# An up projection by seven half products instead of eight, in an eight-core decoder trunk

**Trace summary.** One profiled execution on the slowest core, in us unless ns is written; L12 is line 12 of the kernel. 1 busy time (PEld: TensorE's weight loads), 2 busy tenths in 40 slices (PEclk: granted clock), 3 DMA queues, 4 the chain that ended last, 5 costly groups with the idle time before them and its releaser, 6 DMA issues.

```text
span 3053.6 us, 57461 instructions; the slowest of 8 cores (3041.0 to 3053.6 us)
## 1 busy us (share of the span) xinstructions
PE 2992.6 (98%) x20747; PEld 1944.0 (64%) x20747; DVE 1766.5 (58%) x3719; ACT 863.8 (28%) x1692; POOL 529.2 (17%) x751
## 2 busy tenths in 40 slices
PE   7899999999999999999999999999999999999997
PEld 4566665666666666666666666666666666666664
DVE  3475437656565656646545753565656565665656
ACT  4132123212121213306541412231212131331465
POOL 0130141100000000006322302301010000001531
PEclk9999999999999999999999999999999999999998
DMA  8644625544444444453356357345444544444443
GB/s 193 141 78 85 107 49 100 97 76 75 76 76 76 76 76 72 73 82 65 62 103 131 61 92 112 66 84 98 74 81 75 83 80 78 70 78 79 70 70 126
DMA packets 122565, 263.19 MB, mean 86 GB/s; under 512 B 36272, under 2 KB 64432, under 8 KB 122288
## 3 DMA queue, kind: packets, MB, share of 16 engines
q0 software_dynamic: 74112, 213.48, 42.0%
q1 hardware_dynamic: 43152, 39.06, 4.8%
q10 hardware_dynamic: 5024, 6.98, 0.9%
HBM read 449.11 MB, written 15.97 MB: 152 GB/s over the span
## 4 chain that ended last, share of the span: by engine, by line
PE 93%; DVE 2%; DMA 2%; ACT 1%; issue 1%; SPq 0%; DVEq 0%; POOL 0%; ACTq 0%; POOLq 0%
PE ps L403 85%; PE ps L598 6%; PE ps L504 2%; DMA wb<-w_up 1%; DMA h<-xT 1%; DVE xa L1135 0%; DVE xb L1135 0%; DMA wb<-w_in 0%; DVE h L1229 0%; SPq L1468 0%; DMA xb<-U 0%; DVE U L1057 0%; ACT L724 0%; ACT U L780 0%; DVE h L1128 0%
## 5 line engine op out<-in xcount | busy, mean ns | idle before, releaser
L403 PE MATMUL ps<-xa,wb 128*128 128x364 bf16 (+6 forms) x8736 | 1336.9, 315 | 25.4 <-DMA wb<-w_in 15.3
L403 PE MATMUL ps<-xb,wb 128*128 128x364 bf16 (+6 forms) x8736 | 1311.0, 312 | 2.1 <-DMA wb<-w_up 1.3
L403 PEld LDWEIGHTS ps<-xa,wb 128*128 128x128 bf16 x8736 | 852.8, 98 | 497.8 <-issue 36.0
L403 PEld LDWEIGHTS ps<-xb,wb 128*128 128x128 bf16 x8736 | 852.5, 98 | 450.0 <-issue 5.6
L1176 DVE SCALAR_TENSOR_TENSOR U<-ps,cstt,U 128x348 f32<-128x348 f32 (+3 forms) x1056 | 610.2, 578 | 227.5 <-ACT U L844 138.8
L844 ACT ACTIVATE U<-ps,cstt 128x364 f32<-128x364 f32 (+2 forms) x528 | 292.4, 554 | 1249.8 <-PE ps L403 1249.8
L1128 DVE TENSOR_TENSOR h<-ps,h 128x364 f32<-128x364 f32 (+4 forms) x672 | 349.7, 523 | 418.7 <-PE ps L403 273.2
L1340 POOL DMA_DIRECT2D wb<-w_up x176 | 93.6, 532 | 1042.7 <-PE ps L403 1042.7
L1409 POOL TENSOR_TENSOR U<-U 128x364 f32<-128x364 f32 (+4 forms) x231 | 198.8, 862 | 272.5 <-ACT U L826 247.9
L826 ACT ACTIVATE U<-h 128x364 bf16<-128x364 f32 (+4 forms) x270 | 133.8, 496 | 264.6 <-DVE h L1128 210.0
L1169 DVE COPY ps<-ps 128x2 f32<-128x2 f32 x296 | 49.9, 169 | 223.7 <-ACT U L844 223.6
(11 more groups left out here) (130 smaller groups left out, 1402.3 us busy)
## 6 DMA issues: line engine op xcount, KB each, us to landing
wb<-w_up POOLq DMA_DIRECT2D x176, 512.0 KB, 5.2
wb<-w_in POOLq DMA_DIRECT2D x68, 512.0 KB, 7.1
wb<-w_down POOLq DMA_DIRECT2D x64, 448.0 KB, 5.3
wb<-w_out POOLq DMA_DIRECT2D x32, 512.0 KB, 5.5
wb<-w_down POOLq DMA_DIRECT2D x32, 512.0 KB, 5.5
wb<-ple_gate POOLq DMA_DIRECT2D x32, 512.0 KB, 5.1
h<-xT SPq DMA_DIRECT2D x8, 728.0 KB, 13.1
yT<-h SPq DMA_DIRECT2D x8, 728.0 KB, 3.3
```

Source lines behind the costliest of these rows:

```text
L403: ins = e.matmul(out, lhsT=lhs(k), rhs=rhs(k), start=first and k == ks[0], stop=key is not None and k == ks[-1])
```

**Starting point.**

| | before |
|---|---|
| device time, median (lowest) | 3056.12 us (3054.34 us) |
| span of the profiled execution, slowest core | 3053.6 us |
| TensorE matmul busy | 2992.6 us (98%), 20,747 matmuls |
| VectorE busy | 1766.5 us (58%) |
| ScalarE busy | 863.8 us (28%) |
| GpSimd busy | 529.2 us (17%) |
| moved by DMA | 263.19 MB, mean 86 GB/s |
| share of TensorE in the chain of work that ended last | 93% |

**Task.**

```python
def trunk_layer(h, ...):
    hn = rmsnorm(h, norm_mix)
    z = hn @ w_in                       # (B, S, 4352)
    ...                                 # pooling mixer, Conformer convolution, short convolution
    h = h + concat([y_a, y_b, y_c]) @ w_out
    # gated ConvFFN
    hn = rmsnorm(h, norm_ffn)
    up = hn @ w_up                      # (B, S, 2*5632), D_MODEL = 2048
    upc, new_ffn = causal_dwconv(st_ffn, up, ffn_conv)      # depthwise, 3 taps
    h = h + (silu(upc[..., :D_FF]) * upc[..., D_FF:]) @ w_down
    # per-layer input embedding
    gate = sigmoid(rmsnorm(h, norm_ple) @ ple_gate)
    h = h + (p_i @ ple_proj) * gate
    return h, new_pool, new_conf, new_sc, new_ffn
# two layers, then a final rmsnorm
```

**Change tried.** Blocks 0 to 2 of a layer are projected as before. From block 3 on, a block's two weight rows and two halves of the input channels form a 2 x 2 matrix of 128 x 1,024 blocks, and the columns are two pairs of quarters (269 columns each in layer 0, 261 in layer 1); the 2 x 2 product is done with seven half products P1 to P7 of Strassen's kind in place of eight. VectorE makes four weight sums for each block in bf16, GpSimd and VectorE make the column sums once a layer. ScalarE copies intermediate states of the accumulating banks (`snap1`, `snap2`, `snap4`) to SBUF, VectorE adds them to P2, P4 and P7, of which P2 and P7 begin in banks of their own. Taps, SiLU and product are then done on whole rows of up to 1,072 columns in SBUF. TensorE interleaves the products of two neighbouring blocks, and the down projection comes between runs of 7 to 10 blocks.

The room for this is taken from `h`: the residual is stored to DRAM when the feed-forward part begins, the down projections of the first four groups are copied to SBUF by ScalarE and added to it there by accumulating DMAs, and it is loaded again for the last group, of 12 blocks, which VectorE adds.

```diff
-FGS = (7, 7, 7, 7, 8, 8)
-FST = (0, 7, 14, 21, 28, 36)
+FGS = (8, 8, 8, 8, 12)
+FST = (0, 8, 16, 24, 32)
+SGS = (8, 8, 8, 8, 8, 4)
+SST = (0, 8, 16, 24, 32, 40)
+PLAIN = 3
...
+WQMAX = 269
...
+        wq = lambda l: WQMAX - 8 * l
+        z0 = lambda l: W - 4 * wq(l)
...
+        wsum = lambda j, i: Hb(WSUM_O + (3 * (j % 2) + i) * 512, 1024)
+        xsum = lambda l, i, p: Ub((2 * i + p) * 4 * WQMAX, 8 * wq(l)).rearrange("p (k w) -> p k w", k=8)
+        x_quad = lambda l, k0, p, side: XT[l][:, k0:k0 + 8, z0(l) + (2 * p + side) * wq(l):z0(l) + (2 * p + side + 1) * wq(l)]
...
+            def quarter(l, j, name, out, lhs, rhs, first):
+                for c in range(2):
+                    for k in range(8):
+                        ins = e.matmul(out[:, c, 0:wq(l)], lhsT=lhs[:, 128 * k:128 * k + 128], rhs=rhs(c)[:, k, :], start=first and k == 0, stop=k == 7, skip_group_check=not first)
+                ins.then_inc(*filled.up(l, name, j))
+
+            def seven(l, js, filler):
+                A, B, E, ws, turn = {}, {}, {}, {}, [0]
+
+                def next_pair():
+                    turn[0] += 1
+                    return (0, 4, 6)[(turn[0] - 1) % 3]
+
+                def P1(j):
+                    ws[j] = [next(number) for _ in range(2)]
+                    A[j] = pair_of_banks((l, "A", j), next_pair())
+                    weights(ws[j][0])
+                    w = wb_t[:, ws[j][0] % NWB, 0:1024]
+                    quarter(l, j, "P1", A[j], w, lambda c: x_quad(l, 0, c, 0), True)
+
+                def P7(j):
+                    E[j] = pair_of_banks((l, "E", j), next_pair())
+                    p.wait_ge(*v_wsum.at(l, j, 3))
+                    p.wait_ge(*v_quad.at(l, "T3"))
+                    p.wait_ge(*g_sum.at(l, "T3"))
+                    quarter(l, j, "P7", E[j], wb_t[:, ws[j][1] % NWB, 0:1024], lambda c: x_quad(l, 0, c, 1), True)
+
+                def P6(j):
+                    p.wait_ge(*a_quad.at(l, "snap1", j))
+                    p.wait_ge(*v_wsum.at(l, j, 2))
+                    p.wait_ge(*g_sum.at(l, "T", 2, 1))
+                    quarter(l, j, "P6", A[j], wsum(j, 1), lambda c: xsum(l, 1, c), False)
+
+                def P2(j):
+                    B[j] = pair_of_banks((l, "B", j), 2)
+                    p.wait_ge(*v_wsum.at(l, j, 4))
+                    quarter(l, j, "P2", B[j], wb_t[:, ws[j][0] % NWB, 1024:2048], lambda c: x_quad(l, 8, c, 0), True)
+                    filled.note("w", ws[j][0])
+
+                def P5(j):
+                    p.wait_ge(*a_quad.at(l, "snap2", j))
+                    p.wait_ge(*v_wsum.at(l, j, 1))
+                    quarter(l, j, "P5", A[j], wsum(j, 0), lambda c: xsum(l, 0, c), False)
+
+                def P3(j):
+                    p.wait_ge(*a_quad.at(l, "snap4", j))
+                    p.wait_ge(*v_wsum.at(l, j, 4))
+                    quarter(l, j, "P3", A[j], wsum(j, 2), lambda c: x_quad(l, 8, c, 1), False)
+
+                def P4(j):
+                    p.wait_ge(*v_quad.at(l, "C22", j))
+                    p.wait_ge(*g_sum.at(l, "T", 3, 1))
+                    weights(ws[j][1])
+                    quarter(l, j, "P4", E[j], wb_t[:, ws[j][1] % NWB, 1024:2048], lambda c: xsum(l, 2, c), False)
+                    filled.note("w", ws[j][1])
+
+                for cur, prev, _ in cycles(js):
+                    if cur is not None:
+                        P1(cur)
+                    else:
+                        banks.n = next_pair()
+                        filler()
+                    if prev is not None:
+                        P3(prev)
+                    if cur is not None:
+                        P6(cur)
+                    if prev is not None:
+                        P4(prev)
+                    if cur is not None:
+                        P2(cur)
+                        P5(cur)
+                        P7(cur)
+
...
             def ffn(l):
-                for q in range(len(FGS)):
-                    js = list(range(FST[q], FST[q] + FGS[q]))
-                    if q == 0:
-                        up(l, q, js[0:2])
-                        js = js[2:]
-                    for n, j in enumerate(js):
-                        up(l, q, [j])
-                        if 0 < q < len(FGS) - 1 and n == 1:
-                            down(l, q - 1)
-                down(l, len(FGS) - 2)
-                down(l, len(FGS) - 1)
+                up(l, [0, 1])
+                for j in range(2, PLAIN):
+                    up(l, [j])
+                for js, q in runs():
+                    todo = down(l, q) if q < len(FGS) - 1 else down_last(l)
+
+                    def filler():
+                        next(todo)
+                        next(todo)
+
+                    seven(l, js, filler)
+                    for _ in todo:
+                        pass
 
...
+            def snap_1(l, j):
+                a.wait_ge(*filled.at(l, "P1", j))
+                if j - 1 >= PLAIN:
+                    a.wait_ge(*v_quad.at(l, "C11", j - 1))
+                copied_quad(l, "snap1", j, snap1(l), banks_of(l, "A", j))
+
...
+            def upper(l, j):
+                a.wait_ge(*filled.at(l, "P3", j))
+                if j - 2 >= PLAIN:
+                    a.wait_ge(*v_tap.at(l, j - 2, "state"))
+                copied_quad(l, "C12", j, quad(l, j, 0, 1), banks_of(l, "A", j))
+                quad_freed(l, "A", j, a_quad)
+
+            def tap_row(l, j, i):
+                n = W - fb(l, 0)[0]
+                if i == 0:
+                    a.wait_ge(*v_quad.at(l, "C11", j))
+                    a.wait_ge(*a_quad.at(l, "C12", j))
+                    a.wait_ge(*(v_act.at(l, j - 2) if j - 2 >= PLAIN else v_act.at(l, PLAIN - 1, 2)))
+                else:
+                    a.wait_ge(*v_quad.at(l, "C21", j))
+                    a.wait_ge(*v_quad.at(l, "C22", j))
+                    a.wait_ge(*(v_act.at(l, j - 1) if j - 1 >= PLAIN else v_act.at(l, PLAIN - 1, 2)))
+                e.activation(out=row_acc(j, i)[:, 0:n], in_=up_row(l, j, i)[:, 4:4 + n], func=AF.Identity, scale=cs("ffw", (l * FC + j) * 6 + 3 * i + 2)).then_inc(*a_tap.up(l, j, i))
+
...
+            def staged(l, q, m, b):
+                lo, hi = fb(l, b)
+                key = (l, "down", q, m, b)
+                a.wait_ge(*filled.at(*key))
+                if staged_before[q, m]:
+                    a.wait_ge(*s_acc[slot_of[q, m]].at(l, *staged_before[q, m]))
+                e.activation(out=stg(slot_of[q, m], ROW)[:, lo - fb(l, 0)[0]:hi - fb(l, 0)[0]], in_=bank_of(key)[:, 0:hi - lo], func=AF.Identity).then_inc(*a_down.up(*key))
+                banks.freed(key, a_down)
+
...
+            def weight_sums(l, j, only=(1, 3, 2, 4)):
+
...
+                for n in only:
+                    out, x, y, op, before = {1: (s1, a21, a22, ALU.add, "P5"), 3: (a21, a11, a21, ALU.subtract, None),
+                                             2: (s2, s1, a11, ALU.subtract, "P6"), 4: (s4, a12, s2, ALU.subtract, "P3")}[n]
+                    if before and j - 2 >= PLAIN:
+                        v.wait_ge(*filled.at(l, before, j - 2))
+                    if n != 1:
+                        v.wait_ge(*v_wsum.at(l, j, 2 if n == 4 else 1))
+                    e.tensor_tensor(out=out, in0=x, in1=y, op=op).then_inc(*v_wsum.up(l, j, n))
+
+            def lower(l, j, side):
+
+                snap, name = (snap4(l), "snap4") if side else (snap2(l, j), "snap2")
+                v.wait_ge(*filled.at(l, "P7" if side else "P4", j))
+                v.wait_ge(*a_quad.at(l, name, j))
+                if j - 2 >= PLAIN:
+                    v.wait_ge(*v_tap.at(l, j - 2, "state"))
+                e.tensor_tensor(out=quad(l, j, 1, side), in0=banks_of(l, "E", j), in1=snap, op=ALU.add).then_inc(*v_quad.up(l, ("C21", "C22")[side], j))
+                if not side:
+                    quad_freed(l, "E", j, v_quad)
+
...
+            def tap_row(l, j, i):
+                q = j // 8
+                lo = fb(l, 0)[0]
+                n, npr = W - lo, PE_ - lo
+                o = (l * FC + j) * 6
+                acc, up = row_acc(j, i), up_row(l, j, i)
+                v.wait_ge(*a_tap.at(l, j, i))
+                for k in (1, 0):
+                    if k == 0:
+                        v.wait_ge(*v_tap.at(l, j, i, 1))
+                    ins = e.scalar_tensor_tensor(out=acc[:, 0:npr], in0=up[:, 2 + k:2 + k + npr], scalar=cs("ffw", o + 3 * i + k), in1=acc[:, 0:npr], op0=ALU.mult, op1=ALU.add)
+                    ins.then_inc(*v_tap.up(*((l, j, i, 1) if k else (l, j, i, 0))))
...
+                for js, q in runs():
+                    for cur, prev, older in cycles(js):
+                        if prev is not None:
+                            lower(l, prev, 1)
+                        if older is not None:
+                            tap_row(l, older, 1)
+                            act_row(l, older)
+                        if cur is not None and cur + 1 in js:
```

(198 more changed lines are left out.)

173 lines of the change are left out of this document (120 added, 53 removed).

**Estimate beforehand.** The prediction took TensorE to bound the kernel where the change acts. It summed 3056 - 143 (fewer matmuls) + 45 (25 for handoffs and fills, 20 for residual and accumulations) = 2958 us, between 2915 and 3050 us.

**After the run.** Run time went up by 3.4%.

The changed kernel takes 3157.9 us (median) against 3055.2 us of the kernel before on the same chip: a ratio of 1.034, with a 95% interval of 1.032 to 1.035. It is slower by 103 us. Practically all of the loss arises in the two feed-forward parts: from the last matmuls of the output projection to the norm sums of the embedding part, layer 0 takes 1019 us against 970 us, and layer 1 takes 993 us against 940 us, by the starts of the matmuls.

The account below looks back on a forecast made before the run.

Parts of the forecast that it names:

- TensorE saves 143 us.: Up projections: seven half products cut a block from 14.5 to 12.7 us, 1.75 us x 82 blocks, some 143 us less.
- VectorE stays just under TensorE's pace, at 11.6 us a block: In each new block: bf16 weight sums at some 0.7 us each keep VectorE at 11.6 us, under TensorE's 12.7 us.
- The rival that they run at the 1.22 us: Weight sums at fp32 rate: VectorE paces blocks at 14.3 us, about 3100 us; slower by over 2% had chance 0.15.
- Hand-offs and the fill of ten pipelines cost 25 us.: Seven-product blocks: a charge of 25 us for handoffs between engines and for filling ten pipelines.
- Store and reload of the residual and the accumulations cost 20 us together.: Residual's DRAM traffic: store some 40 us beside three plain blocks of 43 us, plus accumulations; 20 us charged together.
- The forecast had the right worry: Down projection: each 536 KB accumulation may take about 5 us per 3.6 us of down, with four slots of slack.

**Why the prediction was wrong.**

It forecast 2958 us, a gain of 3%, and the kernel became 3.4% slower. The main cause is the accumulating DMA: with the same bytes stored to DRAM and not added there, the changed kernel took 3029.7 us instead of 3157.9 us. The 128 us between them are what the addition costs, and without them the kernel would have been 26 us faster than the 3055.6 us of before. Below, a series is 7 to 10 of the new blocks in a row, and a down stage is the down projection of one group of blocks, between two series; in all of them but the last of a layer, the output is copied to four staging slots and added to the residual in DRAM.

Point by point, in the order of the sum:

- *TensorE saves 143 us.* Nearly right. In a series TensorE had no gap, and a matmul of 269 columns took 115.7 ns (50 us for 432), one of 261 columns 112.4 ns (445 in 50 us). A block takes 12.96 and 12.58 us, against 14.50 and 14.08 us by the windows of before, so 41 blocks in each of two layers save 125 us. The forecast scaled by columns alone; from 357 to 269 columns a matmul became 35 ns shorter where pure scaling gives 37 ns.
- *VectorE stays just under TensorE's pace, at 11.6 us a block, if the weight sums in bf16 take some 0.7 us.* Right: they took 0.69 us, and VectorE was busy 42.8 us of 50, or 11.1 us a block (the forecast's own terms add up to 11.7 us, which changes nothing). The rival that they run at the 1.22 us which an elementwise operation of 1,024 values with fp32 input took before, named as the strongest way to a slower kernel, did not come true; the slowdown has another cause. The Trainium skill gives an elementwise operation on two bf16 tensors in SBUF twice the fp32 rate (VectorE: DVE Perf Modes, The perf-mode tier table); the trace agrees with 0.69 us against the 1.22 us of a row with fp32 input.
- *Hand-offs and the fill of ten pipelines cost 25 us.* Too small. With accumulations, residual traffic and column sums all cut to next to nothing, the kernel still took 2974.3 us: 81 us under before and not 125, so 43 us remain here. With all that cut, TensorE waited 39 us in all for the copies from PSUM at the start of the ten series (12.9 us), for VectorE's adds from PSUM (10.7 us) and for the last block's taps, SiLU and product (15.7 us). The last down stage of layer 0, with the matmuls around it, still took 105 us there, as it did with the plain store, while these need about 93 us at full clock (576 matmuls of 151 ns and some fifty shorter ones): TensorE waits twice for the last block, 5.2 and 2.8 us.
- *Store and reload of the residual and the accumulations cost 20 us together.* This is the step that failed. With the accumulations already cut, cutting the store and the reload as well took 18 us more off the kernel, which alone nearly fills the charge; that left next to nothing for the accumulations, and they took the 128 us. The forecast had the right worry, about 5 us each in 3.6 us of down projection beside weight loads, and then let four staging slots of slack absorb it, without adding up what the DMA engines had to do in a stage. By the busy time of its queue an addition cost the 16 DMA engines 3.0 us and a plain store 1.35 us, and with the rest of the traffic that made 85 us of DMA work for a stage of 64 us, by this estimate. The four slots let 12 us of it run behind the stage; the other 73 us still did not fit. Stages of 62 to 64 us with the plain store took 70 to 77 us, ScalarE waited 284 us for slots, and TensorE behind it; after its waits of 5.5 us and more the next product took 3.65 to 3.76 us, where it takes 2.0 us at full clock.
- *Column sums on GpSimd* had no charge at all. With the sums cut to 16 values the kernel took another 38 us less. VectorE's instructions stand still beside them (4.56 us in place of 0.69 us), and the normalisation that TensorE waits for is among these.

In sum: 3055.6 - 125 (fewer matmuls) + 43 (fills and the last stage) + 18 (store and reload) + 38 (column sums) + 128 (additions in DRAM) = 3158 us, the measured time. That the sum closes is no test, since the 43 us are what was left over after the other terms, though the 39 us of waits come near them. The single terms are differences between runs, taken away in this order; in another order they could share some microseconds differently.

Part of the 128 us is a lower clock. These rows have the busy us, the share of the span and the instructions of each engine, above in the kernel after, below with the plain store:

```profile
PE 2929.3 (93%) x22059; PEld 2086.7 (66%) x22059; DVE 1724.4 (55%) x2699; ACT 1118.1 (35%) x1912; POOL 690.2 (22%) x893
```

```profile
PE 2893.5 (96%) x22059; PEld 2073.6 (68%) x22059; DVE 1727.6 (57%) x2699; ACT 1135.0 (37%) x1912; POOL 648.8 (21%) x893
```

The same 22,059 matmuls kept TensorE busy 36 us longer in the kernel after. There the mean granted clock of the cores is 0.966 to 0.973, with the plain store 0.984 to 0.988, and before the change it was 0.995 or 0.996. So, as an estimate, up to 36 us of the 128 us are matmuls at the lower clock and the rest are waits. No experiment held the clock fixed; it fell behind the waits, and with accumulations, residual traffic and column sums all cut it was 0.991 to 0.993.

**What to carry to other kernels.**

Price a DMA that adds in DRAM by what an addition costs the DMA engines (here 2.2 times a store), beside all that already runs in the same stage: work out the 16 engines' time in the stage and compare it with the stage's length. A few buffers of slack move a little work behind the stage; they do not help when far more is left than fits. Saving 125 us of matmuls was real, but the room that it needed in SBUF was paid for with 146 us of traffic, so an algorithm that saves arithmetic should be judged with the cost of evicting what stood in its place. And vector work given to GpSimd because it is idle can stop VectorE for as long as it runs.

**What the runs showed of the hardware.**

- A DMA of 520 or 536 KB from SBUF to DRAM costs the 16 DMA engines 1.35 us as a store and 3.0 us as an fp32 addition, as an estimate from the busy time of their queue against the same DMAs with 16 columns; beside weight loads, the one of 536 KB landed after 7.0 and 17.8 us.
- The issue of the accumulating DMA also holds GpSimd longer: 848 ns (median) for each, against 534 ns for the plain one; with 16 columns only it was 882 ns, so the bytes are not the reason.
- With 1,024 bf16 values to each partition, VectorE adds two SBUF tensors in 0.69 us; next to a GpSimd sum of 2,152 bf16 values the same instruction took 4.56 us.
- After a wait of 8.8 us TensorE's granted clock was 0.50 for the next product (sixteen matmuls of 269 columns in 3.8 us) and for the one after a further wait of 1 us, and 0.98 in the stretch behind those. After a wait of 7.3 us only the first product took 3.76 us, and the second 2.04 us.
